# Three modulation vectors moved from VectorE dot products to TensorE, and new SBUF homes for four w_out slabs

## The diff under test

Vectors 3, 4 and 2 are computed by TensorE, as vectors 0 and 1 were: 24 slabs of `w_ada` (1024 KB each in SBUF), two at a time in the places W2 and A1, each read by 32 matmuls of one column, into columns 288 to 335 of PSUM bank 3. The slabs come at one in some 3.7 rounds of the heads, from round 18 to round 102 of 128 (the lane halves came at 96 in 108 rounds, up to round 125). VectorE's dot products, the broadcast load of `c` and its activation go from the heads; the lanes of vector 5 in gate/up stay. Slab 0 of `w_out` now goes to the upper half of the first K/V buffer, slab 1 to W0, slab 2 to W2 and slab 3 to W1, in the order 0 to 7; slab 2 waits for the last but one modulation slab, slabs 4 to 7 are as they were.

```diff
-LANES = [(v, col) for v in (3, 4, 2) for col in range(KC)]
-WO_ORDER = (0, 1, 3, 2, 4, 5, 6, 7)
+MODS = [(v, cb) for v in (3, 4, 2) for cb in range(8)]
+MOD_SLOT = ["W2", "A1"]
...
     def mod_slab(self, v, cb, bank):
-        self.add("mod", v, cb, bank, self.bank(bank, "modT", v) if cb == 0 else None)
+        self.add("mod", v, cb, bank, self.freed[bank])
+        if cb == 7:
+            self.freed[bank] = ("modT", v)
...
-        for i in range(len(LANES)):
-            self.add("laneA", i)
+        for v, cb in MODS:
+            self.mod_slab(v, cb, 3)
+            self.slab_load()
             yield
-            self.add("laneB", i)
-            self.lane_load()
-            yield
...
-            if i == 3:
-                self.add("cload")
...
-        self.add("cact")
-        for _ in range(3):
-            self.lane_load()
+        for _ in range(2):
+            self.slab_load()
...
-            if (self.nmod - 8) * 108 < (self.rounds - 17) * 96:
+            if (self.nmod - 8) * 88 < (self.rounds - 17) * 24:
                 self.mod_step()
...
-        for i in WO_ORDER:
+        for i in range(8):
             self.add("woload", i)
...
-    wo = [ar.at(o_, (4096,), BF16) for o_ in (o_W[0], o_W[2], o_W[1], o_KV0 + 8192, o_CS, o_hT, o_hT + 8192, o_hT + 16384)]
+    wo = [ar.at(o_, (4096,), BF16) for o_ in (o_KV0 + 8192, o_W[0], o_W[2], o_W[1], o_CS, o_hT, o_hT + 8192, o_hT + 16384)]
...
-                sl = v256(SC1[cb] if v == 1 else slab[SHIFT_SLOT[cb]])
+                sl = v256(SC1[cb] if v == 1 else slab[SHIFT_SLOT[cb] if v == 0 else MOD_SLOT[cb % 2]])
                 for i in range(2):
+                    col = (256 + 16 * v if v > 1 else 0) + 2 * cb + i
                     for kc in range(KC):
-                        ins = e.matmul(PS[b][:, 2 * cb + i:2 * cb + i + 1], lhsT=sl[:, kc, i * 128:(i + 1) * 128], rhs=cact[:, kc:kc + 1],
+                        ins = e.matmul(PS[b][:, col:col + 1], lhsT=sl[:, kc, i * 128:(i + 1) * 128], rhs=cact[:, kc:kc + 1],
                                        start=(kc == 0), stop=(kc == KC - 1))
...
-            elif kind == "cact":
-                w.wait_ge(*at("cin"))
-                w.wait_ge(*at("modmm", 0, 7))
-                e.activation(out=c_bc, in_=c_in, func=AF.Silu).then_inc(*done("act", "cbc"))
...
-            elif kind == "laneA":
-                i, = a
-                w.wait_ge(*at("cbc"))
-                w.wait_ge(*at("lane", i))
-                if i >= 2:
-                    w.wait_ge(*at("modT", *LANES[i - 2]))
-                lane_half(lane[i % 3], i, 0).then_inc(*done("dve", "lane0", i))
...
-                e.dma_start(out=lane[i % 3], in_=w_ada[v * 8 + col // 2][:, (col % 2) * 2048:(col % 2) * 2048 + 2048]).then_inc(*landed(f"dln{i % 3}", "lane", i))
+                e.dma_start(out=slab[MOD_SLOT[i % 2]], in_=w_ada[v * 8 + cb]).then_inc(*landed("d" + MOD_SLOT[i % 2], "ada", v, cb))
...
             elif kind == "woload":
                 i, = a
-                if i in (0, 2):
-                    w.wait_ge(*at(*plan.slab_end["v" if i == 0 else "q", NH - 1]))
+                if i == 0:
+                    w.wait_ge(*at("omm", 2, NCH - 1))
                 elif i == 1:
-                    w.wait_ge(*at("modT", *LANES[-1]))
+                    w.wait_ge(*at(*plan.slab_end["v", NH - 1]))
+                elif i == 2:
+                    w.wait_ge(*at("modmm", *MODS[-2]))
                 elif i == 3:
-                    w.wait_ge(*at("omm", 2, NCH - 1))
+                    w.wait_ge(*at(*plan.slab_end["q", NH - 1]))
```

More of the change, by code:

```diff
@@ L151, in __init__ @@
         self.ncs = 0
-        self.nlane = 0
+        self.nslab = 0
         self.nada = 0
@@ L195, in ada_load, with slab_load @@
             self.nada += 1
[L197 to L200, removed]
+    def slab_load(self):
+        if self.nslab < len(MODS):
+            self.add("modload", self.nslab)
+            self.nslab += 1
     def mod_jobs(self):
@@ L207, in mod_jobs @@
             yield
-        for i in range(len(LANES)):
-            self.add("laneA", i)
-            yield
-            self.add("laneB", i)
-            self.lane_load()
+        for v, cb in MODS:
+            self.mod_slab(v, cb, 3)
+            self.slab_load()
             yield
     def mod_step(self):
-        if self.nmod < 8 + 2 * len(LANES):
+        if self.nmod < 8 + len(MODS):
             next(self.jobs)
@@ L506, in heads @@
             pos += 4
-        while self.nmod < 8 + 2 * len(LANES):
+        while self.nmod < 8 + len(MODS):
             self.mod_step()
@@ L751, in build_nc @@
     xt = [ar.at(o_, (D,), F32) for o_ in (o_KV0, o_KV0 + 8192, o_CS, o_RT)]
-    c_in = ar.at(o_KV0 + 8192, (D,), F32)
     upad = [ar.at(o_, (L,), F32) for o_ in o_up]
@@ L757, in build_nc @@
     pw = [ar.at(o_pw + i * 1024, (2, 256), BF16) for i in range(2)]
-    lane = [ar.at(o_, (2048,), BF16) for o_ in (o_W[2], o_W[2] + 4096, o_X + 8192)]
     kT = [ar.at(o_, (2, S), BF16) for o_ in (o_KV0, o_KV1)]
@@ L970, in tensor @@
                 v, banks = a
-                w.wait_ge(*at("modT", v, KC - 1))
+                if v == 2:
+                    w.wait_ge(*at("modT", 2))
+                else:
+                    w.wait_ge(*at("modT", 5, KC - 1))
                 for q_, (b, fr) in enumerate(banks):
@@ L1128, in scalar @@
                     w.wait_ge(*at("omm", h - 2, NCH - 1))
-                elif h == 0:
-                    w.wait_ge(*at("cbc"))
                 e.activation(out=vtok[h % 2][:, n2 * 2:n2 * 2 + 2, :], in_=PS[b][:, :].rearrange("p (a b) -> p a b", b=256),
@@ L1200, in scalar @@
                     w.wait_ge(*at(*prior))
-                w.wait_ge(*at("modT", *LANES[-1]))
+                w.wait_ge(*at("modmm", *MODS[-1]))
                 e.activation(out=junk, in_=x1[m % 3], func=AF.Square, accum_out=st(s_, 0)).then_inc(*done("act", "n2ss", m))
@@ L1307, in vector @@
                     w.wait_ge(*at("bias"))
-                    e.tensor_tensor(out=modT[:, v, :], in0=PS[b][:, 0:KC], in1=bT[:, v, :], op=ALU.add).then_inc(*done("dve", "modT", v))
+                    c0 = 256 + 16 * v if v > 1 else 0
+                    e.tensor_tensor(out=modT[:, v, :], in0=PS[b][:, c0:c0 + KC], in1=bT[:, v, :], op=ALU.add).then_inc(*done("dve", "modT", v))
             elif kind == "nrm":
@@ L1480, in vector @@
             elif kind == "a2":
-                w.wait_ge(*at("modT", 4, KC - 1))
+                w.wait_ge(*at("modT", 4))
                 w.wait_ge(*at("g2n"))
@@ L1600, in gpsimd @@
                 e.dma_start(out=slab[n_], in_=w_ada[cb]).then_inc(*landed("d" + n_, "ada", 0, cb))
-            elif kind == "laneload":
+            elif kind == "modload":
                 i, = a
-                v, col = LANES[i]
-                if i >= 3:
-                    w.wait_ge(*at("lane1", i - 3))
+                v, cb = MODS[i]
+                if i >= 2:
+                    w.wait_ge(*at("modmm", *MODS[i - 2]))
                 else:
                     w.wait_ge(*at("modmm", 0, 7))
-                e.dma_start(out=lane[i % 3], in_=w_ada[v * 8 + col // 2][:, (col % 2) * 2048:(col % 2) * 2048 + 2048]).then_inc(*landed(f"dln{i % 3}", "lane", i))
+                e.dma_start(out=slab[MOD_SLOT[i % 2]], in_=w_ada[v * 8 + cb]).then_inc(*landed("d" + MOD_SLOT[i % 2], "ada", v, cb))
             elif kind == "winload":
@@ L1717, in sync @@
                     ins.then_inc(*(landed(f"dstg{k % 2}", "pst", k) if th else landed(f"dstg{k % 2}")))
-            elif kind == "cload":
-                w.wait_ge(*at("modmm", 0, 3))
-                e.dma_start(out=c_in, in_=crow.partition_broadcast(128)).then_inc(*landed("dcin", "cin"))
             elif kind == "csload":
@@ L1894 @@
     wa = f(w_ada)[0]
-    lanes = wa[:, 4096:].reshape(D, 32, 2, 128).transpose(1, 3, 2, 0).reshape(32, 128, 4096)
+    lanes = wa[:, 10240:].reshape(D, 8, 2, 128).transpose(1, 3, 2, 0).reshape(8, 128, 4096)
     shared = {
-        "w_ada": np.concatenate([tiles(np.ascontiguousarray(wa[:, :4096]), 256), lanes], axis=0), "b_ada": pp(f(b_ada)[0]),
+        "w_ada": np.concatenate([tiles(np.ascontiguousarray(wa[:, :10240]), 256), lanes], axis=0), "b_ada": pp(f(b_ada)[0]),
         "g1n": pp(f(norm1_g)[0]), "g2n": pp(f(norm2_g)[0]), "fg": f(final_g),
```

## What the kernel has to compute

```python
mod = (silu(c) @ w_ada + b_ada)[:, None, :]                  # (B, 1, 6*2048)
sh1, sc1, g1, sh2, sc2, g2 = split(mod, 6)                    # vectors v = 0..5
h = rmsnorm(x, norm1_g) * (1 + sc1) + sh1
pool, q, k, v, g = split(h @ w_in)                            # 5 x 1024 columns
pool_out = (window_mean(pool) - pool) @ pool_w * pool_scale   # windows 2, 4, 8, 16
ret = retention(rotary(q), rotary(k), v, decay, both directions)   # 4 heads, chunks of 128
mixed = concat(pool_out, silu(g) * headnorm(ret)) @ w_out
x = x + g1 * mixed
h2 = rmsnorm(x, norm2_g) * (1 + sc2) + sh2
x = x + g2 * ((silu(h2 @ w_gate) * (h2 @ w_up)) @ w_down)
return rmsnorm(x, final_g)                                    # x: 2048 tokens x 2048
```

## Baseline

| what | value |
|---|---|
| time, median of 3 runs | 2977.67 us (2975.91 to 2980.45) |
| profiled execution: time, span of the core shown | 2976.82 us, 2975.3 us |
| PE (TensorE matmul) busy | 2793.1 us (94%) |
| DVE (VectorE) busy | 976.3 us (33%) |
| ACT (ScalarE) busy | 609.1 us (20%) |
| chain that ended last, by engine | PE 84%, DVE 6%, DMA 4%, ACT 2% |
| PE busy from 370 to 520 / 520 to 670 / 670 to 820 us | 139.23 / 138.49 / 141.34 us of 150 |
| DVE busy in the same stretches | 108.33 / 107.48 / 110.50 us of 150 |
| PE busy, granted clock, from 875 to 898 us | 6.99 us of 23, 0.69 |

### Profiler output for the unedited kernel

One profiled execution on the slowest core, in us unless ns is written; L12 is line 12 of the kernel. 1 busy time (PEld: TensorE's weight loads), 2 busy tenths in 40 slices (PEclk: granted clock), 3 DMA queues, 4 the chain that ended last, 5 costly groups with the idle time before them and its releaser, 6 DMA issues.

```text
span 2975.3 us, 37699 instructions; the slowest of 8 cores (2966.0 to 2975.3 us)
## 1 busy us (share of the span) xinstructions
PE 2793.1 (94%) x14736; PEld 1370.7 (46%) x14736; DVE 976.3 (33%) x1787; ACT 609.1 (20%) x1214; POOL 144.5 (5%) x272
## 2 busy tenths in 40 slices
PE   2788899999979999999999999999999999999998
PEld 1344455555544444444444444444444444444443
DVE  1465577777746662111111111111101012121222
ACT  1524243435344332100000000000010001000000
POOL 1000000000000000000000000000000000000010
PEclk9889999999999999999999999999999999999999
DMA  9784456565674659653444444444432575959473
GB/s 189 202 158 95 107 104 126 108 124 104 132 139 145 224 186 186 116 107 76 86 87 80 85 91 85 79 85 89 89 71 66 186 258 171 320 179 319 166 257 136
DMA packets 84783, 417.61 MB, mean 140 GB/s; under 512 B 10240, under 2 KB 18560, under 8 KB 46336
## 3 DMA queue, kind: packets, MB, share of 16 engines
q0 software_dynamic: 39104, 241.71, 39.9%
q1 hardware_dynamic: 45504, 173.48, 16.9%
HBM read 496.42 MB, written 91.23 MB: 198 GB/s over the span
## 4 chain that ended last, share of the span: by engine, by line
PE 84%; DVE 6%; DMA 4%; another core or an unknown queue 2%; issue 2%; ACT 2%; SPq 0%; DVEq 0%; POOL 0%; ACTq 0%; POOLq 0%
PE ps L1020 41%; PE ps L1034 19%; PE ps L832 10%; PE ps L990 7%; PE ps L904 3%; DMA arena<-w_out 1%; PE ps L1046 1%; DVE arena L1257 1%; DMA arena<-x 1%; PE ps L957 1%; DVE arena L1440 1%; DMA catT<-arena 1%; DMA arena<-w_ada 1%; DVE arena L1424 1%
## 5 line engine op out<-in xcount | busy, mean ns | idle before, releaser
L1020 PE MATMUL ps<-arena 128*128 128x512 bf16 x5632 | 1216.1, 379 | 0.8 <-ACT arena L1194 0.8
L1020 PEld LDWEIGHTS ps<-arena 128*128 128x128 bf16 x5632 | 550.9, 98 | 664.8 <-issue 1.0
L1034 PE MATMUL ps<-arena 128*128 128x512 bf16 x2640 | 570.0, 379 | 0.0
L832 PE MATMUL ps<-arena 128*128 128x512 bf16 x2048 | 473.2, 387 | 16.2 <-DMA arena<-w_in 5.8
L1537 DVE TENSOR_TENSOR arena<-ps,arena 128x512 bf16<-128x512 f32 x176 | 121.7, 692 | 1051.3 <-PE ps L1020 1028.7
L1034 PEld LDWEIGHTS ps<-arena 128*128 128x128 bf16 x2640 | 258.3, 98 | 311.5
L1236 ACT ACTIVATE arena<-ps 128x512 f32<-128x512 f32 x176 | 105.1, 597 | 1083.6 <-PE ps L1020 980.1
L832 PEld LDWEIGHTS ps<-arena 128*128 128x128 bf16 x2048 | 200.2, 100 | 247.9 <-issue 36.9
L990 PE MATMUL ps<-arena 128*128 128x512 bf16 x1024 | 232.5, 384 | 15.9 <-DMA arena<-w_out 15.9
L1563 DVE TENSOR_TENSOR arena<-ps,arena 128x512 f32<-128x512 f32 x64 | 44.0, 688 | 462.5 <-PE ps L1034 367.6
L990 PEld LDWEIGHTS ps<-arena 128*128 128x128 bf16 x1024 | 99.5, 99 | 130.2 <-issue 22.2
(11 more groups left out here) (114 smaller groups left out, 1439.9 us busy)
## 6 DMA issues: line engine op xcount, KB each, us to landing
arena<-wsc POOLq DMA_DIRECT2D x80, 1024.0 KB, 6.8
arena<-x SPq DMA_DIRECT2D x32, 1024.0 KB, 12.8
arena<-w_ada POOLq DMA_DIRECT2D x24, 1024.0 KB, 18.6
arena<-w_ada POOLq DMA_DIRECT2D x48, 512.0 KB, 6.2
arena<-w_gate POOLq DMA_DIRECT2D x22, 1024.0 KB, 13.4
arena<-w_up POOLq DMA_DIRECT2D x22, 1024.0 KB, 16.7
actd<-arena SPq DMA_DIRECT2D x88, 256.0 KB, 2.8
arena<-w_in POOLq DMA_DIRECT2D x20, 1024.0 KB, 13.1
```

The costliest lines, as they stand in the source:

```text
L832: ins = e.matmul(PS[b][:, :], lhsT=sl[:, kc, fc * 128:(fc + 1) * 128], rhs=hT[tt][:, kc, :], start=(kc == 0), stop=(kc == KC - 1))
L1020: ins = e.matmul(PS[gb + which][:, :].rearrange("p (a b) -> p a b", b=128), lhsT=src[:, kc, jj * 128:(jj + 1) * 128], rhs=h2T[tt][:, :, kc ...
L1034: ins = e.matmul(PS[bo + m][:, :], lhsT=ch[:, i, m * 128:(m + 1) * 128], rhs=sl[:, i, :], start=(jg == 0 and i == 0), stop=(jg == NDS - 1 ...
```

## Forecast, written ahead of the run

TensorE, busy for 139 of 150 us, was taken to bound the heads. The terms +24 - 18 - 3 - 10 - 2 = -9 us gave 2968.5 us, between 2957 and 2984.

## On the chip

Change in run time: -0.67%.

The kernel takes 2958.88 us in the median of 4 runs (2957.71 to 2961.43) against 2976.79 us (2975.52 to 2980.45): a ratio of 0.9933, 95% interval [0.9911, 0.9956], or 18 us less. The forecast was 9 us less.

A forecast was written before the change was run, and what follows sets the result against it.

The forecast's parts named there:

- the sum for the heads: Heads: 24 us of slabs added on TensorE, less 18 us of waits and 3 us of filled waits; some 3 us longer.
- the relief: Heads: without VectorE's products, about 18 of TensorE's 23.9 us of state-update waits go; slabs standing before waits fill 3 us.
- The price of the slabs: Heads: 24 modulation slabs of 32 one-column matmuls on TensorE, at 0.99 us each, add about 24 us.
- The waits for ScalarE's normalized output: Heads: TensorE's waits for this output, 9.8 us, were to stay.
- The wait for w_out: Start of output projection: slabs 1 and 2 go some 30 us earlier; the 15.9 us wait loses about 10, clock perhaps 2.
- The strongest case against: Recurrence latency holds, waits shrink only 5 us; last w_out slabs hardly earlier, 3 us back: about 2994 us; slower had 0.20.

## Review

### Why the prediction came out on the right side and at half the size

The main cause: VectorE's products stood in its order ahead of work that TensorE waits for. With the products cut to 64 of their 1024 columns, and nothing added to TensorE, the heads fell from 502.6 to 477.1 us. The change takes the products away whole and pays for it with slabs on TensorE; together the heads lost 15 us (502.6 to 487.5). The output projection lost 12 us (268.5 to 256.6), because the modulation ends earlier, and 6 us were given back ahead of the heads.

The step that failed is the sum for the heads: 24 us of slabs, less 18 us of waits and 3 us of slabs that fill waits, made them 3 us longer. They came out 15 us shorter. The largest miss is the relief: 25.5 us were measured where 18 were forecast, and by a count of TensorE's starts, below, it was 35 where 21 were. The slabs were 5 us too dear. The output projection was right in its sum. That the total was not further off is luck: the 6 us lost ahead of the heads, which the forecast did not have, hide a third of the 18 us by which it missed the heads.

**The price of the slabs, forecast at 24 us, was 19 us.** It was read off a row of the chain in which one slab of 32 one-column matmuls took 0.99 us. That row stood behind a wait, at a granted clock of 0.50 and with its matmuls 27 ns apart, and it ends with the last matmul's end: the next matmul had started 0.86 us after the slab's first, so the row holds a drain that other work covers. In the heads the same 32 matmuls are 25 ns apart; the chain after the change (start, us, what; L846 is the slabs' matmul) has:

```profile
370.66 0.78 PE ps L846 x32
...
387.26 0.78 PE ps L846 x32
```

From a slab's first matmul to the start of what follows it is 0.80 us, so 24 slabs are 19 us. The Trainium skill's page "TensorE: Matmul & The Clock Gate" says, under "Wait — 56ns, not 53.3ns?", that start-to-start never drops below about 25 ns however few columns a matmul has; the trace agrees with 25 ns. And not all of the 19 us lengthen the heads: with 28 of every 32 matmuls taken out (17 us) the heads fell by only 11.5 us. So slabs filled some 5 us of waits, where 3 were forecast.

**The relief from VectorE, forecast at 18 us and 3 us more for slabs that fill waits, is the largest miss.** The products cut short gave 25.5 us without any slab, and the 96 short products that stayed still caused 3.8 us of waits. Three things were too small in the forecast. The waits for the state update went further than the 18 of 23.9 us that were credited (2.8 us are left). The waits for ScalarE's normalized output were taken to stay at 9.8 us and fell to 4.2. A part of that has the same cause: by the costliest groups of the pages, ScalarE's casts of the state waited 109.3 us for VectorE's update before, 78.9 us with the products cut short and 63.8 us after (before and after, xcount, busy us and mean ns, idle time before it and what ended most of it):

```profile
L1169 ACT ACTIVATE arena<-arena 128x512 bf16<-128x512 f32 x120 | 74.6, 626 | 125.3 <-DVE arena L1440 109.3
...
L1161 ACT ACTIVATE arena<-arena 128x512 bf16<-128x512 f32 x120 | 74.2, 625 | 70.7 <-DVE arena L1420 63.8
```

But the waits for the normalized output were still 7.9 us with the products cut short, so most of their fall came with the rest of the change; which part of it is not shown. And a wait costs TensorE more than the idle time that the view of waits names, because the drain of the matmul before it counts as busy: a 128x512 matmul is shown 379 ns long where the next one starts 217 ns after it. Counted from one matmul's start to the next, between the first state product and the last projection group, on core 1 of each kernel (xcount, mean ns; slow ones are steps over 400 ns):

| from > to | before | after | products cut short | 28 of 32 matmuls out |
|---|---|---|---|---|
| projection > state product | x64, 492 | x49, 253 | x64, 315 | x49, 242 |
| value group > state product | x15, 497 | x12, 109 | x15, 180 | x12, 109 |
| state product > state product, slow ones | x14, 707 | x6, 745 | x9, 733 | x8, 730 |
| scores > output product | x47, 389 | x47, 192 | x47, 319 | x47, 240 |

Undisturbed, these steps are 217, 109, 113 and 56 ns. The excess before is 64 x 275 + 15 x 388 + 14 x 594 + 47 x 333 ns = 47 us, where the view of waits names 38.1 us on the same core and stretch (28.7 for VectorE, 9.4 for ScalarE); after the change it is 2 + 0 + 4 + 6 = 12 us. So 35 us came back where the forecast had 21. The 23 slabs of this stretch (the first lies ahead of it) cost 18.5 us; that leaves 17 us, and the heads of this core fell by 17.4 us (502.6 to 485.2).

**The wait for w_out, forecast 10 us shorter with 2 us of clock behind it, came out as said in the sum: 12 us.** The wait itself lost 8 us on the cores shown (15.9 to 7.6). The reason given was that a slab of w_out no longer waits for the last lane and frees four slabs behind it. That is what the runs show, and they place it more exactly: with the old homes and the old order put back, the output projection stays at 256.7 us; with the new homes alone and the products on VectorE it is 262.2; with the old homes and lanes that merely end at round 113 instead of 125 it is 258.1. The early end of the modulation does it. The clock gave some 2 us: 19 steps between the output projection's matmuls took 426 or 427 ns before, at the lower clock level, against 216 at the higher, and 8 steps after. In the first matmuls behind the wait the clock still was low, 5.62 us for 16 against 6.56 us before and 3.45 at the higher level. TensorE was busy for 7 of 23 us around the wait before, at a granted clock of 0.69, and for 15 of 23 us after, at 0.85 (length, busy time of PE, weight load, DVE, ACT, POOL, then the granted clock, DMA share, GB/s):

```profile
870.00:893.00 23.00, 15.07 (x83) 7.84 (x82) 8.67 (x20) 7.61 (x18) 0.00 (x0) 0.85 0.59 160
```

**Not foreseen: 6 us lost ahead of the first state product.** The first slab of the heads came at round 18, and its release sent a third 1 MB load, of w_ada, out beside two of w_in, at 342 us. Four small stores of the pooling, issued at 335 us on another queue, then took 21 us instead of 15 to land, and ScalarE, and with it TensorE, waited for them. With the first slab five rounds later the stretch was back at 82 us. The Trainium skill's page "DMA: Bandwidth & Descriptors" says under "Issuing engines are not separate DMA queues" that transfers from all engines run on the same 16 DMA engines and interleave; the trace agrees, with 14.8 against 21.3 us for the same store on its own queue. The prediction expected no cost from the loads because their bytes were the same; what changed was when one of them came: before, the first reload of a lane, of half the size, left at 361 us, behind the stores.

**The strongest case against, about 2994 us, did not happen.** It rested on the recurrence's own latency holding the state product and on w_out landing hardly earlier; the cut products (waits of 4.0 us left for the update) and the shorter output projection rule out both.

Not settled: on four of eight cores a projection group waits 2.4 to 3.4 us for w_in (near 658 us on the core shown), and these are the four slowest cores. The load that it waits for took 17.2 to 18.4 us from issue to landing on these four and 13.1 to 15.5 us on the others. With the later first slab 0.4 us of that wait is left, on one core, but why it strikes four cores was not tried.

### What to carry to other kernels

Work on an engine that is off the limit still costs the limit when it stands, in that engine's order, ahead of what the limit waits for; price it by the starts of the limiting engine's instructions, not by the idle time alone, and count the waits behind a second engine fed by the same one. Price a block of short matmuls from one that has work behind it. And before moving work to a busier engine, see whether ending it earlier gives the same: here the old products, one half lane in every round from the same start, took 0.9938 of the time before [0.9919, 0.9958] against 0.9933 [0.9911, 0.9956] for the whole change; by the time the two can't be told apart.

### What the runs showed of the hardware that was not expected

A 128x128 weight load with a one-column matmul repeats every 25 ns in the heads, although the profile gives each weight load 95 to 108 ns and each such matmul 163 to 168 ns: the durations overlap, and only the starts tell the rate. A 128 KB store to HBM takes 1.7 to 2.6 us from issue to landing near 300 us, where no large load is under way; beside two 1 MB loads and one of 512 KB it takes 15 us, and 21 us with a third 1 MB load.
